# Values of an attention head in fp32r: which operand is stationary

## The chip, the cores and the metric

One Trainium2 chip, a program on all 8 of its cores (two dies of four). Each core computes 128 of the 1024 tokens from its own copy of the weights; the cores exchange nothing. The time is that of the slowest core, in device microseconds (us).

## The reference, cut to what matters

One decoder layer in float32: 1024 tokens, model width 1024. After a normalisation there are 16 heads of width 64: 8 of forgetting attention ("fox", over all 1024 keys) and 8 of dilated attention. Then come an output product, cross-attention to 256 memory tokens, and an MLP of width 4096. For a head of the first kind:

```
s = einsum('bqhd,bkhd->bhqk', qblk, k) * scale          # 128 queries x 1024 keys
s = s + (cblk[..., :, None] - c[:, :, None, :])         # forgetting bias, then causal mask
p = softmax(s, axis=-1)
y = einsum('bhqk,bkhd->bqhd', p, v)                     # 128 queries x 64
...
x = x + concat(A, B) @ w_out
x = x + CrossAttn(RMSNorm(x), RMSNorm(mem))
x = x + relu(RMSNorm(x) @ w_up)^2 @ w_down
```

The change is to the last product of a head, `p` times `v`.

## The kernel before, in words

**Precision.** A float32 operand `a` is split into two fp32r parts, `a_hi` (a copy written as fp32r, by ScalarE) and `a_lo = a - a_hi` (by VectorE). A product is the sum of high x high, high x low and low x high, accumulated in PSUM: three matmuls of fp32r. Plain fp32 matmuls, which the profile shows as two passes each, stand where no split was made.

**One head.** For head u, TensorE forms the scores in `psS[u % 2]` (`scores`, L724), VectorE adds the mask and finds the row extreme ("max"), ScalarE takes the exponential into `S` with its row sum ("exp"), TensorE transposes `S` by blocks of 128 keys (`prob_transposes`, L740), ScalarE copies the transposed probabilities as high parts and VectorE subtracts for the low parts ("pT"). They lie in `pT_hl[:, b, 0, :]` (high) and `pT_hl[:, b, 1, :]` (low), 128 keys on the partitions by 128 queries. The values are split likewise ("v"): `v_hl[:, b, 0:64]` high, `[64:128]` low. Fox heads (0 to 7) have 8 blocks of keys, dilated ones (8 to 15) 6.

**Values before.** `prob_values` (L746) makes, per block, one matmul: the 128 columns of `v_hl` stationary, the 256 columns of `pT_hl` moving. The result in `psO[:, u % 2, 0:256]` has 128 partitions (64 of the high values, 64 of the low) by 256 columns (128 queries with high, 128 with low probabilities): four quadrants. VectorE adds the two column halves ("add", L1424, into `y_parts`), and `fold_output` (L758) multiplies `y_parts` as stationary operand with `fold`, two identities on top of each other, which adds the two partition halves and turns the result to queries by 64. VectorE scales that by the reciprocal of the row sum ("y", L1428 and L1431).

**Order.** Each engine runs a list written out by hand. On TensorE, head u is: the first half of the key products of a pair of heads three steps ahead (`key_products`, L707, 12 matmuls), the fold of head u - 1, the transposes of head u, the other 12 key products, the scores of head u + 1, the values of head u. From head 13 on, key products of the memory (`xk_unit`, L774) stand in place of the key products. After head 15 follow `xk_unit(3)` with the last fold in its middle, and the transposes of `y`. ScalarE and VectorE walk `attention_events` (L127). There the "y" of head u - 1 stands ahead of "pT" of head u up to u = 12 and behind it from u = 13.

**Waits around the change.** The values of head u wait for `v_ready`, for the low probabilities (`pT_dve`), and for the scaled output of head u - 2 (`y_out`), since `psO` has two places. The exponential of head u waits for `y_out` too.

**DMA.** SyncE issues the weights in the order of their use, each as soon as its place is free; the later weights (from `xk` unit 3 on) wait for the last key products of the heads.

Of the kernel before, what the change touches and what calls it, by code (L numbers as in the profile page):

```python
# [23 lines left out]
P = 128  # L24
T = 1024
D = 1024
KT = D // P
TT = T // P
HALF = 512
# [3 lines left out]
HEAD = 64  # L33
HEADS = 16
# [92 lines left out]
def attention_events():  # L127
    ev = []
    highs = {2 * p - 5: [("w hi", U_K + p)] for p in range(3, PAIRS)}
    highs |= {8: [("mT hi", 0), ("mT hi", 1), ("mT hi", 2)], 10: [("mT hi", 4), ("mT hi", 5), ("mT hi", 6)]}  # L130
    highs[9] += [("mT hi", 3)]
    highs |= {11: [("w hi", U_XK), ("mT hi", 7)]} | {u: [("w hi", U_XK + u - 11)] for u in range(12, HEADS)}
    for u in range(HEADS):
        lows = [(kind.replace("hi", "lo"), n) for kind, n in highs.get(u - 1, [])]
        ev.append(("max", u))
        if u:
            ev.append(("add", u - 1))
        if u >= 9:
            ev += lows
        if u + 2 < 2 * PAIRS:  # L140
            ev.append(("K", u + 2))
        ev += [("exp", u), ("v", u)]
        if u < 9:
            ev += lows
        if u == 0:
            ev += [("w", U_K + 2), ("pT", u), ("K twice", u + 2)]
        elif u < 13:
            ev += [("K twice", u + 2), ("y", u - 1), ("pT", u)]
        else:
            ev += [("K twice", u + 2)] * (u == 13) + [("pT", u), ("y", u - 1)]  # L150
        if u >= 14:
            ev.append(("xk", u - 14))
        ev += highs.get(u, [])
        if u + 3 < 2 * PAIRS:
            ev.append(("Ks", u + 3))
    ev.append(("add", HEADS - 1))
    return ev + [("w lo", U_XK + 4), ("y", HEADS - 1)]


# [35 lines left out]
def hybrid_layer(nc, x, xT_tiles, mem, memT, g_mix, w_in, b_forget, w_out, g_xattn, g_mem, w_xq, w_xk, w_xv, w_xo,  # L195
                 g_mlp, w_up, w_down, g_final, ident_c, causal_c, dilated_c, bias_k_c, bias_q_c, out):
    f32, f32r = mybir.dt.float32, mybir.dt.float32r
    ALU, ACT, AX = mybir.AluOpType, mybir.ActivationFunctionType, mybir.AxisListType
# [14 lines left out]
    def at(name, shape, dt, kb):  # L213
        return nc.alloc_sbuf_tensor_at(name, shape, dt, offset=base + int(kb * KB))
# [10 lines left out]
    y = at("y", [P, D], f32, 115)  # L225
# [6 lines left out]
    S = at("S", [P, T], f32, 173)  # L232
    v_hl = at("v_hl", [P, TT, 2 * HEAD], f32r, 177)
    pT_hl = at("pT_hl", [P, TT, 2, P], f32r, 181)
    fold = at("fold", [P, HEAD], f32, 114.75)
    y_parts = at("y_parts", [P, P], f32, 140.25)

    xT = [at(f"xT{i}", [P, T], f32, 92 + 4 * i) for i in range(3)]
    x_nat = [at(f"x_nat{i}", [P, D], f32, 104 + 8 * i) for i in range(2)]
# [37 lines left out]
    ident = at("ident", [P, P], f32, 205)  # L277
    smalls = iter(205.5 + i / 16 for i in range(32))

    def small(name, n, rows=P):  # L280
        return at(name, [rows, n], f32, next(smalls))
# [3 lines left out]
    row_min, row_sum, row_inv = small("row_min", 2), small("row_sum", 2), small("row_inv", 2)  # L285
# [94 lines left out]
    with ExitStack() as ctx:  # L380
        def sem(name):
            return ctx.enter_context(nc.semaphore(name))
# [3 lines left out]
        psO = ctx.enter_context(nc.psum_tensor("psO", [P, 2, HALF], f32))  # L386
# [33 lines left out]
        qk_done, max_done, exp_done, tr_done, pv_done, y_out = (  # L420
            sem(s) for s in ("qk_done", "max_done", "exp_done", "tr_done", "pv_done", "y_out"))
        pT_act, pT_dve = sem("pT_act"), sem("pT_dve")
        v_hi, v_ready, fold_set, y_added, y_folded = (sem(s) for s in ("v_hi", "v_ready", "fold_set", "y_added", "y_folded"))

        turned, turned_hi, turned_lo = sem("turned"), sem("turned_hi"), sem("turned_lo")
        res_done, xg_done, qscale_done = sem("res_done"), sem("xg_done"), sem("qscale_done")
# [36 lines left out]
        def bank(g):  # L463
            return fox_banks[g] if g < G_VA else psG[g % 2][:]
# [136 lines left out]
        def _(pe):  # L601
# [87 lines left out]
            for i in range(TT + MT):  # L689
                dst = psS[0][:, tile(i)] if i < TT else psS[1][:, tile(i - TT)]  # L690
                mm = nc.tensor.matmul(dst, ones[:], diag[:, i, :], start=True, stop=True)
# [3 lines left out]
            for half in range(2):  # L695
# [3 lines left out]
                for k in range(KT):  # L699
                    nc.tensor.matmul(bank(g)[:], gate_hl[:, k * GATE_STEP:k * GATE_STEP + P], hT_hi[:, k, cs], start=(k == 0), stop=False)  # L700
                    mm = nc.tensor.matmul(bank(g)[:], gate_hl[:, k * GATE_STEP:k * GATE_STEP + P], hT_lo[:, k, cs], start=False, stop=(k == KT - 1))
# [44 lines left out]
            def prob_values(u):  # L746

                pe.wait_ge(v_ready, u + 1)
                pe.wait_ge(pT_dve, 2 * (u + 1))
                if u >= 2:  # L750
                    pe.wait_ge(y_out, u - 1)
                n = blocks_of(u)
                for b in range(n):
                    mm = nc.tensor.matmul(psO[:, u % 2, 0:2 * P], v_hl[:, b, :], pT_hl[:, b, :, :].rearrange("p s t -> p (s t)"),  # L754
                                          start=(b == 0), stop=(b == n - 1))
                mm.then_inc(pv_done, 1)

            def fold_output(u):  # L758

                if u == 0:  # L760
                    pe.wait_ge(fold_set, 1)
                pe.wait_ge(y_added, u + 1)
                nc.tensor.matmul(psO[:, u % 2, HALF - HEAD:HALF], y_parts[:], fold[:], start=True, stop=True).then_inc(y_folded, 1)

            def before_turn(q):
                return 12
# [7 lines left out]
            def xk_unit(i, k0=0, k1=KT):  # L774

                g, n = G_XK + i, UNIT["xk", i]
                if k0 == 0:
                    pe.wait_ge(*g_free(g))
                    pe.wait_ge(*lo_ready(n))
                    if i == 0:  # L780
                        pe.wait_ge(mT_lo_done, KT)
                w_h, w_l = part_hi(n)
                for k in range(k0, k1):
                    ks = tile(k)
                    nc.tensor.matmul(bank(g)[:, 0:N_MEM], w_h[:, ks], mT_hi[:, k, :], start=(k == 0), stop=False)  # L785
                    nc.tensor.matmul(bank(g)[:, 0:N_MEM], w_h[:, ks], mT_lo[:, k, :], start=False, stop=False)  # L786
                    mm = nc.tensor.matmul(bank(g)[:, 0:N_MEM], w_l[:, ks], mT_hi[:, k, :], start=False, stop=(k == KT - 1))
                if k1 == KT:
                    mm.then_inc(g_done, 1)
# [23 lines left out]
            for p in range(PAIRS):  # L813
                col = pair_col(p, HALF, 0)
                mm = nc.tensor.transpose(psS[0][:, tile(p)], q_rows[:, col:col + P], ident[:])
# [8 lines left out]
            for u in range(HEADS):  # L824
                ahead = u + 3 < 2 * PAIRS
                if ahead:
                    key_products(u + 3, 0, before_turn(u + 3))
                if u >= 13:
                    xk_unit(u - 13, 0, 4)
                if u:  # L830
                    fold_output(u - 1)
                prob_transposes(u)
                if ahead:
                    key_products(u + 3, before_turn(u + 3), 3 * KT)
                if u >= 13:
                    xk_unit(u - 13, 4, KT)
                if u + 1 < HEADS:
                    scores(u + 1)
                prob_values(u)

            xk_unit(3, 0, 4)
            fold_output(HEADS - 1)
            xk_unit(3, 4, KT)
            pe.wait_ge(y_out, HEADS)
            for k in range(KT):
                mm = nc.tensor.transpose(psS[0][:, tile(k)], y[:, tile(k)], ident[:])
# [19 lines left out]
            for half in range(2):  # L868
                for part in range(2):
                    if half == 0:  # L870
                        pe.wait_ge(turned_lo, 2 + part)
                    j = 4 * half + 2 * part
# [402 lines left out]
        def _(dve):  # L1275
            chained = [0]

            def link(instruction):

                chained[0] += 1  # L1280
                instruction.then_inc(chain, 1)
                dve.wait_ge(chain, chained[0])
# [20 lines left out]
            for ev in first_events() + attention_events() + last_events():  # L1303
                kind, i = ev[0], ev[1] if len(ev) > 1 else None
# [65 lines left out]
                    nc.vector.tensor_scalar(neg_hi[:], cum_hi[:, OWN:T].bitcast(f32), -1.0, None, ALU.mult).then_inc(forget_dve, 1)  # L1370
                    nc.vector.tensor_scalar(neg_lo[:], cum_lo[:, OWN:T].bitcast(f32), -1.0, None, ALU.mult).then_inc(forget_dve, 1)
                elif kind == "qT":
                    nc.vector.tensor_tensor(fold[:], ident[:, 0:HEAD], ident[:, HEAD:P], ALU.add).then_inc(fold_set, 1)
                    for h in range(2):
                        dve.wait_ge(q_hi, h + 1)
                        src = psS[0][h * HEAD:(h + 1) * HEAD, :].rearrange("d (p t) -> d p t", t=P)
# [1 line left out]
                elif kind == "K":  # L1378
                    p, g = i // 2, G_K + i
# [10 lines left out]
                elif kind == "Ks":  # L1390
                    g, (tok, _cols) = G_K + i, chunk_of(i)
                    n = tok.stop - tok.start
# [17 lines left out]
                elif kind == "v":  # L1410
                    v, n = (v_fox, TT) if i < HEADS // 2 else (v_dil, DIL_BLOCKS)
                    dve.wait_ge(v_hi, i + 1)
                    low(v_hl[:, 0:n, HEAD:2 * HEAD], v[:, :, i % 8 * HEAD:(i % 8 + 1) * HEAD], v_hl[:, 0:n, 0:HEAD], v_ready)
                elif kind == "pT":
                    for half, (b0, b1) in enumerate(((0, 4), (4, blocks_of(i)))):
                        dve.wait_ge(pT_act, 2 * i + half + 1)
                        low(pT_hl[:, b0:b1, 1, :], psS[i % 2][:, b0 * P:b1 * P].rearrange("p (k t) -> p k t", t=P),
                            pT_hl[:, b0:b1, 0, :], pT_dve)
                elif kind == "add":

                    dve.wait_ge(pv_done, i + 1)
                    if i:
                        dve.wait_ge(y_folded, i)
                    nc.vector.tensor_reduce(y_parts[:], psO[:, i % 2, 0:2 * P].rearrange("p (s t) -> p t s", t=P), AX.X, ALU.add).then_inc(y_added, 1)  # L1424
                elif kind == "y":
                    j = slice(i % 2, i % 2 + 1)
                    dve.wait_ge(exp_done, i + 1)
                    link(nc.vector.reciprocal(row_inv[:, j], row_sum[:, j]))  # L1428
                    dve.wait_ge(y_folded, i + 1)
                    col = pair_col(i // 2, HALF, 0) + i % 2 * HEAD  # L1430
                    nc.vector.tensor_scalar(y[:, col:col + HEAD], psO[:, i % 2, HALF - HEAD:HALF], row_inv[:, j], None, ALU.mult).then_inc(y_out, 1)  # L1431
                elif kind == "yT":
                    dve.wait_ge(turned_hi, 1)
                    low(yT_lo[:], quarters(psS[0][:]), yT_hi[:], turned_lo)
# [5 lines left out]
                elif kind in ("xT", "oT"):  # L1440
                    half = ev[-1]
                    dve.wait_ge(turned_hi, {("xT", 0): 2, ("xT", 1): 6}.get((kind, i), 4) + half)
                    j, ks = 1 if kind == "oT" else 0, slice(4 * half, 4 * half + 4)
# [147 lines left out]
```

## Time and profile before

| | |
|---|---|
| median of the runs | 414.87 us |
| profiled execution | 415.51 us, span 413.6 us on its slowest core (410.9 to 413.6 us on all) |
| TensorE busy | 402.3 us, 97% |
| VectorE, ScalarE busy | 292.1 and 288.7 us |
| HBM traffic | 80.19 MB read, 196 GB/s over the span |
| heads (scores to values) | about 120 to 231 us of the span |
| output product to MLP | about 247 to 405 us |

A busy time counts an engine from start to end of its instructions; matmuls overlap, and their ends are modelled, so TensorE's busy share is an upper bound of its use. The pace of matmuls, the distance from one start to the next, is read from the chain of waits (which lists consecutive pieces with their times) or from the start times.

### The profile page before, as it was taken

The numbers are of one execution on the slowest core, as the hardware profiler recorded it, in microseconds if no ns is written. First come the engines' busy times: TensorE is split into PE (matmuls) and PEld (weight loads), VectorE is DVE, ScalarE is ACT, GpSimd is POOL, SyncE is SP. The second block draws the span as 40 slices with busy tenths as digits, with TensorE's granted clock in tenths as the row PEclk, the third lists the DMA queues.
The fourth block names the chain that finished last, engine by engine and source line by source line (L and its number), as shares of the span: only waits on it lengthen the run. The fifth ranks groups of instructions, "written<-read, shape, count | busy, mean of one in ns | idle before, by whom it ended". The sixth has DMA issues, their size and how long they took to land.

```text
span 413.6 us, 5757 instructions; the slowest of 8 cores (410.9 to 413.6 us)
## 1 busy us (share of the span) xinstructions
PE 402.3 (97%) x2110; PEld 346.1 (84%) x2110; DVE 292.1 (71%) x442; ACT 288.7 (70%) x435; POOL 23.5 (6%) x19
## 2 busy tenths in 40 slices
PE   8999999999999999999999999999998999999994
PEld 8887878888788888999999998788876878888883
DVE  2545622347758667889998859894478899988784
ACT  3645767456658766979986655785484999888752
POOL 1000000005310201210200000000000000000000
PEclk9999999999999999999999999999999999999999
DMA  6999636923265101043119999999999799999801
GB/s 142 250 182 256 223 127 201 278 60 100 59 155 148 51 4 54 20 138 105 53 60 263 286 221 314 286 302 305 337 338 305 252 293 323 324 321 314 321 27 51
DMA packets 57939, 81.16 MB, mean 196 GB/s; under 512 B 6264, under 2 KB 31176, under 8 KB 57768
## 3 DMA queue, kind: packets, MB, share of 16 engines
q1 hardware_dynamic: 57784, 80.73, 66.0%
q8 instruction: 17, 0.28, 0.3%
q0 software_dynamic: 128, 0.07, 0.1%
q14 instruction: 10, 0.08, 0.1%
HBM read 80.19 MB, written 0.89 MB: 196 GB/s over the span
## 4 chain that ended last, share of the span: by engine, by line
PE 75%; DMA 8%; DVE 6%; SPq 4%; ACT 4%; issue 2%; ACTq 0%; DVEq 0%
PE psG L720 18%; PE psO L974 9%; PE psG L617 4%; PE psG L618 4%; PE psG L619 4%; DMA xT<-in_xT 4%; DVE w_lo L1285 3%; PE psO L754 3%; PE psS L743 3%; PE psG L958 3%; PE psG L960 3%; PE psG L959 3%; DMA x_nat<-in_x 2%; PE psG L785 2%; PE psG L786 2%
## 5 line engine op out<-in xcount | busy, mean ns | idle before, releaser
L1285 DVE TENSOR_TENSOR w_lo<-raw,w_hi 128x1024 fp32r<-128x1024 f32 (+1 forms) x119 | 139.4, 1210 | 41.0 <-ACT w_hi L1022 40.6
L1022 ACT ACTIVATE w_hi<-raw 128x1024 fp32r<-128x1024 f32 (+1 forms) x127 | 128.7, 1047 | 33.4 <-DMA raw<-in_w_in 19.6
L720 PE MATMUL psG<-hT_hi,w_hi 128*128 128x512 f32 (+1 forms) x128 | 46.9, 366 | 0.4 <-ACT q_rows L1022 0.4
L720 PE MATMUL psG<-hT_hi,w_lo 128*128 128x512 f32 (+1 forms) x128 | 45.7, 357 | 0.0
L720 PE MATMUL psG<-hT_lo,w_hi 128*128 128x512 f32 (+1 forms) x128 | 45.6, 356 | 0.0
L1261 POOL TENSOR_TENSOR w_lo<-raw,w_hi 128x1024 fp32r<-128x1024 f32 x8 | 20.1, 2516 | 167.1 <-ACT w_hi L1022 167.0
L1127 ACT ACTIVATE k_hh<-k_scaled 64x512 fp32r<-64x512 f32 (+1 forms) x32 | 18.0, 564 | 15.8 <-DVE k_scaled L1396 15.4
L720 PEld LDWEIGHTS psG<-hT_hi,w_hi 128*128 128x128 f32 x128 | 24.1, 188 | 3.0 <-ACT q_rows L1022 0.8
L720 PEld LDWEIGHTS psG<-hT_hi,w_lo 128*128 128x128 f32 x128 | 24.0, 188 | 2.6
L720 PEld LDWEIGHTS psG<-hT_lo,w_hi 128*128 128x128 f32 x128 | 24.1, 188 | 2.2
L958 PE MATMUL psG<-w_hi,aT_hi 128*128 128x512 f32 x64 | 25.1, 392 | 0.0
L960 PE MATMUL psG<-w_hi,aT_lo 128*128 128x512 f32 x64 | 24.9, 390 | 0.0
L959 PE MATMUL psG<-w_lo,aT_hi 128*128 128x512 f32 x64 | 24.9, 390 | 0.0
L1285 DVE TENSOR_TENSOR pT_hl<-psS,pT_hl 128x512 fp32r<-128x512 f32 (+1 forms) x32 | 18.4, 618 | 8.2 <-ACT pT_hl L1022 8.1
L1384 DVE TENSOR_TENSOR k_lb<-k_scaled,k_hh 64x512 fp32r<-64x512 f32 (+1 forms) x32 | 20.6, 644 | 2.9 <-ACT k_hh L1127 2.7
L618 PE MATMUL psG<-w_lo,hT_hi 128*128 128x512 f32 x56 | 21.8, 389 | 0.0
L617 PE MATMUL psG<-w_hi,hT_hi 128*128 128x512 f32 x56 | 21.8, 389 | 0.0
L619 PE MATMUL psG<-w_hi,hT_lo 128*128 128x512 f32 x56 | 21.8, 389 | 0.0
L1141 ACT ACTIVATE S<-S,row_min 128x1024 f32<-128x1024 f32 (+1 forms) x16 | 16.3, 1020 | 5.7 <-DVE row_min L1407 5.2
L974 PE MATMUL psO<-w_hi,sqT_hi 128*128 128x512 f32 x56 | 18.0, 403 | 0.6 <-DVE sqT_lo L1285 0.6
L1309 DVE SCALAR_TENSOR_TENSOR hT_lo<-xT,mix_gain,hT_hi 128x512 fp32r<-128x512 f32 x16 | 11.6, 748 | 9.9 <-ACT hT_hi L1022 9.9
L785 PE MATMUL psG<-mT_hi,w_hi 128*128 128x256 f32 x64 | 18.5, 289 | 0.0
(240 smaller groups left out, 915.7 us busy)
## 6 DMA issues: line engine op xcount, KB each, us to landing
raw<-in_w_up SPq DMA_DIRECT2D x32, 512.0 KB, 12.4
raw<-in_w_down SPq DMA_DIRECT2D x32, 512.0 KB, 13.6
raw<-in_w_in SPq DMA_DIRECT2D x23, 512.0 KB, 7.0
xT<-in_xT SPq DMA_DIRECT2D x16, 256.0 KB, 8.6
x_nat<-in_x SPq DMA_DIRECT2D x8, 512.0 KB, 6.5
raw<-in_w_out SPq DMA_DIRECT2D x8, 512.0 KB, 12.5
raw<-in_w_xv SPq DMA_DIRECT2D x8, 512.0 KB, 15.4
raw<-in_w_xq SPq DMA_DIRECT2D x8, 512.0 KB, 18.1
```

What stands on the lines that cost most here:

```text
L617: nc.tensor.matmul(bank(g)[:], hi[:, k, tok], w_h[:, cs], start=starts, stop=False)
L618: nc.tensor.matmul(bank(g)[:], hi[:, k, tok], w_l[:, cs], start=False, stop=False)
L619: mm = nc.tensor.matmul(bank(g)[:], lo[:, k, tok], w_h[:, cs], start=False, stop=ends)
L720: mm = nc.tensor.matmul(dst, w[:, tile(k)], h[:, k, tok], start=(r == 0), stop=(r == 3 * KT - 1))
L785: nc.tensor.matmul(bank(g)[:, 0:N_MEM], w_h[:, ks], mT_hi[:, k, :], start=(k == 0), stop=False)
L958: nc.tensor.matmul(bank(g)[:], aT_hi[0][:, k, :], w_h[:, cs], start=(k == 0), stop=False)
L959: nc.tensor.matmul(bank(g)[:], aT_hi[0][:, k, :], w_l[:, cs], start=False, stop=False)
L960: mm = nc.tensor.matmul(bank(g)[:], aT_lo[0][:, k, :], w_h[:, cs], start=False, stop=(k == KT - 1))
L974: mm = nc.tensor.matmul(psO[:, half, :], a[f % 2][:, j, :], w[:, half * HALF:(half + 1) * HALF], start=(f == 0 and j == 0 and i == 0), sto ...
L1022: nc.scalar.activation(dst, src, ACT.Copy, scale=scale).then_inc(done, 1)
L1285: nc.vector.tensor_tensor(dst, src, hi.bitcast(f32), ALU.subtract).then_inc(done, 1)
L1384: e = nc.vector.tensor_tensor(k_lb[a][h][0:HEAD, cols], src, k_hh[a][h][0:HEAD, cols].bitcast(f32), ALU.subtract)
```

## The change: what it does

Per block, the high probabilities become stationary and `v_hl` (128 columns) moves, giving high x high and high x low in 128 columns; then the low probabilities become stationary and the 64 columns of high values move, adding into the first 64 columns. Queries are on the partitions at once, so the quadrant sum and the fold (with `fold`, `y_parts`, and three semaphores) go. VectorE scales the upper half into `y_low`, then scales the lower half and adds `y_low` to it in one instruction. The product of low with low parts is no longer formed.

```diff
@@ attention_events
         ev.append(("max", u))
-        if u:
-            ev.append(("add", u - 1))
...
-    ev.append(("add", HEADS - 1))
     return ev + [("w lo", U_XK + 4), ("y", HEADS - 1)]
@@ hybrid_layer
-    fold = at("fold", [P, HEAD], f32, 114.75)
-    y_parts = at("y_parts", [P, P], f32, 140.25)
+    y_low = at("y_low", [P, HEAD], f32, 140.25)
...
-        v_hi, v_ready, fold_set, y_added, y_folded = (sem(s) for s in ("v_hi", "v_ready", "fold_set", "y_added", "y_folded"))
+        v_hi, v_ready = sem("v_hi"), sem("v_ready")
@@ prob_values
                 for b in range(n):
-                    mm = nc.tensor.matmul(psO[:, u % 2, 0:2 * P], v_hl[:, b, :], pT_hl[:, b, :, :].rearrange("p s t -> p (s t)"),
-                                          start=(b == 0), stop=(b == n - 1))
+                    nc.tensor.matmul(psO[:, u % 2, 0:P], pT_hl[:, b, 0, :], v_hl[:, b, :], start=(b == 0), stop=False)
+                    mm = nc.tensor.matmul(psO[:, u % 2, 0:HEAD], pT_hl[:, b, 1, :], v_hl[:, b, 0:HEAD], start=False, stop=(b == n - 1))
                 mm.then_inc(pv_done, 1)
-
-            def fold_output(u):
-
-                if u == 0:
-                    pe.wait_ge(fold_set, 1)
-                pe.wait_ge(y_added, u + 1)
-                nc.tensor.matmul(psO[:, u % 2, HALF - HEAD:HALF], y_parts[:], fold[:], start=True, stop=True).then_inc(y_folded, 1)
@@ TensorE's order
-                if u:
-                    fold_output(u - 1)
                 prob_transposes(u)
...
-            xk_unit(3, 0, 4)
-            fold_output(HEADS - 1)
-            xk_unit(3, 4, KT)
+            xk_unit(3)
             pe.wait_ge(y_out, HEADS)
@@ VectorE, "qT"
-                    nc.vector.tensor_tensor(fold[:], ident[:, 0:HEAD], ident[:, HEAD:P], ALU.add).then_inc(fold_set, 1)
@@ VectorE, "add" and "y"
-                elif kind == "add":
-
-                    dve.wait_ge(pv_done, i + 1)
-                    if i:
-                        dve.wait_ge(y_folded, i)
-                    nc.vector.tensor_reduce(y_parts[:], psO[:, i % 2, 0:2 * P].rearrange("p (s t) -> p t s", t=P), AX.X, ALU.add).then_inc(y_added, 1)
                 elif kind == "y":
                     j = slice(i % 2, i % 2 + 1)
                     dve.wait_ge(exp_done, i + 1)
                     link(nc.vector.reciprocal(row_inv[:, j], row_sum[:, j]))
-                    dve.wait_ge(y_folded, i + 1)
+                    dve.wait_ge(pv_done, i + 1)
                     col = pair_col(i // 2, HALF, 0) + i % 2 * HEAD
-                    nc.vector.tensor_scalar(y[:, col:col + HEAD], psO[:, i % 2, HALF - HEAD:HALF], row_inv[:, j], None, ALU.mult).then_inc(y_out, 1)
+                    link(nc.vector.tensor_scalar(y_low[:], psO[:, i % 2, HEAD:P], row_inv[:, j], None, ALU.mult))
+                    nc.vector.scalar_tensor_tensor(y[:, col:col + HEAD], psO[:, i % 2, 0:HEAD], row_inv[:, j], y_low[:],
+                                                   ALU.mult, ALU.add).then_inc(y_out, 1)
```

## Rows read from the trace of the kernel before

**Rows 1.** The page: span, part 1 (busy us, share, instructions), granted clock by slices.

```profile
span 413.6 us, 5757 instructions; the slowest of 8 cores (410.9 to 413.6 us)
...
PE 402.3 (97%) x2110; PEld 346.1 (84%) x2110; DVE 292.1 (71%) x442; ACT 288.7 (70%) x435; POOL 23.5 (6%) x19
...
PEclk9999999999999999999999999999999999999999
```

**Rows 2.** Stretches: length; PE, PEld, DVE, ACT, POOL busy; granted clock, DMA share, GB/s.

```profile
130.40:180.00 49.60, 49.60 (x294) 44.55 (x293) 36.90 (x71) 36.49 (x60) 7.22 (x3) 1.00 0.16 45
180.00:231.00 51.00, 50.41 (x369) 49.63 (x368) 45.96 (x104) 44.11 (x87) 4.82 (x2) 1.00 0.49 133
231.00:247.00 16.00, 16.00 (x136) 16.00 (x135) 10.93 (x16) 8.70 (x9) 0.00 (x0) 1.00 0.99 265
...
305.00:340.00 35.00, 33.07 (x150) 26.04 (x149) 30.46 (x33) 28.74 (x38) 0.00 (x0) 1.00 0.89 283
```

**Rows 3.** Waits of PE, whole span: line, releaser: us in total, times, longest.

```profile
PE psS L860 <- DVE X L1456: 1.3, 2, 1.1
...
PE psO L974 <- DVE sqT_lo L1285: 0.6, 1, 0.6
...
PE psO L754 <- issue: 0.6, 2, 0.4
...
PE psG L617 <- DVE w_lo L1285: 0.2, 1, 0.2
```

**Rows 4.** Groups of PE by shape: count | busy us, mean ns | idle before.

```profile
L720 PE MATMUL psG<-hT_hi,w_hi 128*128 128x352 f32 x64 | 21.3, 333 | 0.0
...
L754 PE MATMUL psO<-pT_hl,v_hl 128*128 128x256 f32 x112 | 16.1, 283 | 0.6 <-issue 0.6
L743 PE MATMUL psS<-ident,S 128*128 128x128 f32 x112 | 15.1, 275 | 0.0
...
L763 PE MATMUL psO<-fold,y_parts 128*128 128x64 f32 x32 | 5.3, 246 | 0.0
```

**Rows 5.** Groups of weight loads by shape.

```profile
L754 PEld LDWEIGHTS psO<-pT_hl,v_hl 128*128 128x128 f32 x112 | 14.9, 189 | 1.7 <-issue 0.9
L743 PEld LDWEIGHTS psS<-ident,S 128*128 128x128 f32 x112 | 12.7, 147 | 0.5 <-ACT S L1141 0.5
```

**Rows 6.** The chain that ended last: start us, us, what (three stretches).

```profile
83.70 2.25 PE psS L691 x20
...
130.67 0.95 PE psO L754 x8
131.62 2.73 PE psG L720 x12
134.36 0.17 PE psO L763 x2
134.53 0.88 PE psS L743 x8
...
279.28 1.73 PE psS L885 x8
```

**Rows 7.** Single instructions of PE and PEld around a fold: start us, us, engine, line.

```profile
134.20 0.22 PE L763 MATMUL psO<-fold,y_parts 128*128 128x64 f32 x1
...
134.25 0.27 PE L763 MATMUL psO<-fold,y_parts 128*128 128x64 f32 x1
...
134.25 0.26 PEld L743 LDWEIGHTS psS<-ident,S 128*128 128x128 f32 x2
...
134.36 0.39 PE L743 MATMUL psS<-ident,S 128*128 128x128 f32 x2
```

**Rows 8.** Groups of DVE by shape, 130.4 to 231 us.

```profile
L1424 DVE TENSOR_REDUCE y_parts<-psO 128x128 f32<-128x256 f32 x15 | 6.3, 420 | 0.1
...
L1431 DVE TENSOR_SCALAR y<-psO,row_inv 128x64 f32<-128x64 f32 x15 | 4.3, 284 | 0.5
...
L1388 DVE SCALAR_TENSOR_TENSOR mT_lo<-mT,m_gain,mT_hi 128x256 fp32r<-128x256 f32 x8 | 3.9, 533 | 0.0
```

## The prediction

> **What bounds the kernel now.** The page's first part, with its row of clocks, comes first: TensorE is busy for 97% of the span, VectorE for 71%, and TensorE's granted clock has a 9 in every slice, the 2.4 GHz level [rows 1]. Next the stretches: in the two that hold the sixteen heads, 130.4 to 231 us, PE is busy 49.60 of 49.60 us and 50.41 of 51.00 us, while VectorE is busy 36.90 and 45.96 us [rows 2]. Then PE's waits: 2.7 us in these four lines, 0.6 of it at the line to be changed [rows 3]. A busy PE is no PE at its peak, though, so the price of the change is not in busy shares but in how far apart one matmul starts from the next; that is read from the chain of waits, where an entry's time over its count is a pace. There the old values of a head take 0.95 us for 8 blocks, 119 ns a block, the key products 2.73 us for 12, 227 ns for 512 columns, and the transposes of the probabilities 0.88 us for 8, 110 ns for 128 columns [rows 6]. All lie on the chain back to back, so TensorE time added here is added to the span until something later gives it back.
>
> What comes later is nearly as tight on two sides: from 231 us on the DMA engines are busy 0.99 and 0.89 of two stretches [rows 2], and PE waits there for little.
>
> **What the change does to TensorE.** The sixteen heads have 8 x 8 + 8 x 6 = 112 blocks [rows 4]. Before, a block is one weight load (128 columns of values, high and low) and one matmul of 256 columns. After, it is two loads (the high and the low probabilities, 128 columns each) and two matmuls, of 128 and of 64 columns. Moving columns fall from 256 to 192 a block; loads double.
>
> No row shows an fp32r matmul with fewer than 256 moving columns (the shapes are 512, 448, 352 and 256; [rows 4] has two of them), so the price has to be bounded.
>
> *By columns alone.* 227 ns at 512 and 119 ns at 256 make 0.42 ns a column and 11 ns for each matmul: 65 and 38 ns, 103 ns a block, 16 ns less than before.
>
> *By weight loads.* The transposes move just 128 columns, also behind a load of 128 each, and still come at 110 ns [rows 6], where columns alone would make 65. In [rows 7] the first of these loads begins at 134.25 us, as the matmul ahead of it starts, and its own matmul comes at 134.36; so a load costs about 110 ns when the matmul ahead is short. The transposes' loads have shorter records than the values' (147 against 189 ns, [rows 5]), so 110 is the lower bound, and the upper is the 119 ns at which these same fp32r tiles, load and matmul, come today. Two matmuls a block: 220 to 238 ns.
>
> *As full fp32.* Matmuls of plain fp32 are issued as two passes. L691 takes 2.25 us for 20 passes of 128 columns, 225 ns a product; L885 takes 1.73 us for 8 passes of 256, 432 ns a product or 1.69 ns a column [rows 6]. 192 columns at 1.69 ns are 324 ns a block; 225 ns and the fold's 170 ns for its 64 columns make 395 ns, the upper end.
>
> I take 238 ns. The tiles are the ones of L754 with their roles exchanged, their loads have its 189 ns and not the transposes' 147, and it is the nearest row by type. So 238 - 119 = 119 ns more a block, times 112: **+13.3 us**. With 220 ns it is 101 ns, +11.3 us.
>
> The Trainium skill, "TensorE: Matmul & The Clock Gate", section "LDWEIGHTS (loading the stationary operand)", lets a load take its columns over 1.2 GHz, 107 ns here, whatever the moving side does. Priced so, as an estimate from that page, a block is 214 ns and the term +10.6 us; the 110 ns of the trace lies close to it.
>
> **The folds.** Each of the 16 fold products takes 0.17 us on the chain, two passes [rows 6]; the loads after it hide behind the key product ahead of it as its own did. Gone: 16 x 0.17 = **-2.7 us**. Its wait for the quadrant sum showed no time.
>
> **VectorE.** Each head loses a reduction of 420 ns (15 of the 16 stand in [rows 8]). The scaling of 64 columns, 284 ns, stays in another form, and one scalar-tensor-tensor of 64 columns is added. That form takes 533 ns at 256 columns, the upper bound; the lower is the 284 ns of the scaling. So VectorE's time a head changes by -0.14 to +0.11 us and a link; in 180 to 231 us it has 5 us free [rows 2]. I cost it at nothing: what hides it is the TensorE time of a head, which grows. If that cover were gone, 16 x 0.11 = 1.8 us would show. The scaling now waits for the values rather than the fold. For heads 0 to 11 the values ended long before; behind that wait stand the low probabilities of the next head, which PE needs. For heads 12 to 14 it stands after them. After the last head the key products of the memory, 24 matmuls of about 120 ns, cover it. The sum that stood ahead of the low probabilities goes, so PE's 0.6 us at L754 [rows 3] should shrink. No DMA is issued, moved or removed, and neither SP's nor POOL's queue is passed.
>
> **What is given back.** The stream of later weights is freed by the last key products, ahead of the values of head 12, when 64 + 24 = 88 of the 112 blocks are done. So 79% of the delay moves that stream with it; the rest, some 2.3 us, gives the DMA a head start, worth at most the 2.7 us that PE waits [rows 3]. I take **-1.0 us**, with 0 and -2.7 as ends.
>
> **Sum.** The profiled execution took 415.5 us (span 413.6 and 1.9 around it), 0.6 above the median of the runs. 415.5 + 13.3 - 2.7 - 1.0 = 425.1; less 0.6 it is **424.5 us**, +2.3%. With the lower load price, 11.3 us, and 2.7 us given back it is 421; with nothing given back 425.5.
>
> **Rivals.**
> *Short fp32r matmuls run like full fp32.* For it: one column a cycle is shown from 256 columns upward only, and every shorter product that is no transpose, L691 and L763, costs as plain fp32. Against it: 512 and 256 columns lie on one line, with no sign of a bend. A block is 324 to 395 ns, 205 to 276 more, +23.0 to +30.9 us; less 2.7, 1.0 and 0.6 that gives 434 to 442 us. I take the lower end, 434 to 438, since L885 shows the plain cost per column.
>
> *The load of the low half hides (not slower).* In [rows 7] the fold's second pass starts 0.05 us after its first, though it has a load of its own. If loads can run ahead like that behind the 128-column matmul, a block is 110 + 55 = 165 ns: 46 more, +5.2 us, so 415.5 + 5.2 - 2.7 - 1.0 - 0.6 = 416.4 us. It decides below about 225 ns a block, where the total falls within 2%. Against it: the transposes right behind show no such gain at 128 columns, and both passes of the fold have the same stationary tile, where here two tiles alternate. The Trainium skill, same page, section "Back-to-back issue gap", states 81 ns a matmul for sustained pairs of load and 128-column matmul; by that, an estimate, a block is 162 ns and the total about the same 416. The 110 ns of the transposes speaks against it.
>
> *Only columns count.* 16 ns less a block, -1.8 us, and the folds: 415.5 - 1.8 - 2.7 - 0.6 = 410 us. The 110 ns speaks against it.
>
> **How the numbers follow.** Two per cent, about what a measurement of this kernel can tell from no change, is 8.3 us: 423.2. Chances: the forecast 0.47 (421 to 425.5, three quarters of it above 423.2), full fp32 0.36, the hidden load 0.10, columns 0.07. Slower by over 2%: 0.36 + 0.35 = 0.71. Faster by over 2% needs 406.6, under every case: 0.02. Within 2%: 0.27. The range takes the forecast and the lower part of the full-fp32 case, 420 to 438; outside lie the two cheap cases, 0.17, and the dear end. The forecast's own range is 421 to 425.5.
>
> **What would show it.** In the chain after, the 16 matmuls for the values of a head with 8 blocks: 1.9 us in all is the forecast, 2.6 us or more full fp32, 1.3 us a hidden load, 0.8 us columns alone. The records tell passes too: 224 matmuls on the two lines if each is one instruction, more if plain fp32. The folds' 0.17 us are gone, and the key products stay at 2.73 us for 12. VectorE's busy time changes by under 3 us. PE's waits between 231 and 405 us should fall, not rise. I am wrong if a block is outside 220 to 238 ns, or if it is inside and the span grows by over 13 us (a new wait, at the scaled halves first) or under 6 us (more given back).

## The result, and the profile after

The changed kernel takes 423.8 us against 415.0 us: ratio 1.020, interval 1.018 to 1.022. The forecast was 424.5 us. The times are medians of four runs each, the ratio is of the fast runs alone (one slow run of each kernel, 435.5 and 474.9 us, is left out). The sign, the size and the bound (weight loads) held; the terms of the sum were off in both directions and partly cancelled.

Read in the order of the prediction: the first rows are the page's span and busy times, the second the groups of TensorE and of its weight loads by shape (count | busy us, mean ns | idle before).

```profile
span 421.0 us, 5900 instructions; the slowest of 8 cores (419.2 to 421.0 us)
...
PE 409.1 (97%) x2190; PEld 353.7 (84%) x2190; DVE 291.9 (69%) x441; ACT 289.0 (69%) x435; POOL 23.4 (6%) x19
```

```profile
L751 PE MATMUL psO<-v_hl,pT_hl 128*128 128x64 f32 x112 | 25.4, 246 | 0.0
L750 PE MATMUL psO<-v_hl,pT_hl 128*128 128x128 f32 x112 | 25.2, 296 | 0.5 <-issue 0.4
...
L751 PEld LDWEIGHTS psO<-v_hl,pT_hl 128*128 128x128 f32 x112 | 21.5, 192 | 0.3
L750 PEld LDWEIGHTS psO<-v_hl,pT_hl 128*128 128x128 f32 x112 | 21.5, 192 | 1.2 <-issue 0.9
```

TensorE is as busy as before, 97% [rows 1], of a longer span: the share alone could not have told the price. The groups say what became of [rows 4]: 112 matmuls became 224, each one record. A short fp32r matmul has one record here, where the 16 plain fp32 folds had 32 [rows 4]. VectorE's total is unchanged (292.1 before, 291.9 after).

The chain that ended last, for one head of 8 blocks (start us, us, what), beside [rows 6]:

```profile
129.58 0.06 PE psO L750
129.64 0.08 PE psO L751
129.72 0.14 PE psO L750
129.86 0.08 PE psO L751
...
131.20 0.08 PE psO L751
131.29 2.81 PE psG L716 x12
134.10 0.88 PE psS L739 x8
```

The 16 matmuls go from 129.58 to 131.29, 1.71 us, where 8 took 0.95 us. Twelve key products and eight transposes stand as before, with 0.08 us of the last load counted to the key products, and no fold stands between them; with the 0.08 us the values take 1.79 us, 224 ns a block. A pair is 0.14 + 0.08 = 0.22 us, but the split is misleading: the 64-column matmul starts soon after its partner, and the next 128-column one late. The starts of the loads show the pace (the same stretch; start us, us, engine, line):

```profile
129.42 0.19 PEld L751 LDWEIGHTS psO<-v_hl,pT_hl 128*128 128x128 f32 x1
129.53 0.19 PEld L750 LDWEIGHTS psO<-v_hl,pT_hl 128*128 128x128 f32 x1
129.64 0.19 PEld L751 LDWEIGHTS psO<-v_hl,pT_hl 128*128 128x128 f32 x1
129.75 0.19 PEld L750 LDWEIGHTS psO<-v_hl,pT_hl 128*128 128x128 f32 x1
129.86 0.19 PEld L751 LDWEIGHTS psO<-v_hl,pT_hl 128*128 128x128 f32 x1
129.98 0.19 PEld L750 LDWEIGHTS psO<-v_hl,pT_hl 128*128 128x128 f32 x1
```

One load begins every 0.11 us (0.56 us for five, 0.112 each), whether it precedes 64 or 128 moving columns.

Where the time went is seen from the first and last start of the value matmuls (duration min/median/max, first and last start us). Before, then after:

```profile
L754 PE MATMUL psO<-pT_hl,v_hl x112: 277/282/357, 130.5 to 231.2; 128*128 128x256 f32 x112
```

```profile
L750 PE MATMUL psO<-v_hl,pT_hl x112: 223/306/308, 129.4 to 238.7; 128*128 128x128 f32 x112
...
L751 PE MATMUL psO<-v_hl,pT_hl x112: 242/246/248, 129.5 to 238.8; 128*128 128x64 f32 x112
```

This stretch, called the heads' stretch below, grew from 100.7 to 109.4 us: +8.7 us, which is the whole result. It repeats well: on the eight cores it is 100.6 to 100.8 us before and 109.3 to 109.4 us after. The two spans differ by 7.4 us only, because the first value matmul came at 130.5 us before and at 129.4 us after, and that start varies from core to core in both profiles (127.9 to 130.5 and 127.7 to 129.4 us). What follows the stretch took 413.6 - 231.2 = 182.4 us before and 421.0 - 238.8 = 182.2 us after; the last of the 16 folds stood there, at 232.9 us, and the other 15 inside the stretch.

### The profile page after: what moved, and what is told of

Same layout as the page of the kernel before. It is cut to its first block, busy times and chain, and to the rows that moved or that the text cites. A ratio compares the mean times of both kernels' runs of the same rounds, so it can differ in the third digit from the quotient of the medians.

```text
span 421.0 us, 5900 instructions; the slowest of 8 cores (419.2 to 421.0 us)
## 1 busy us (share of the span) xinstructions
PE 409.1 (97%) x2190; PEld 353.7 (84%) x2190; DVE 291.9 (69%) x441; ACT 289.0 (69%) x435; POOL 23.4 (6%) x19
## 4 chain that ended last, share of the span: by engine, by line
PE 86%; DVE 5%; ACT 3%; DMA 2%; issue 2%; SPq 0%; ACTq 0%; DVEq 0%
PE psG L716 18%; PE psO L959 9%; PE psG L613 4%; PE psG L615 4%; PE psG L614 4%; PE psO L750 4%; DVE w_lo L1270 3%; PE psS L739 3%; PE psG L943 3%; PE psG L945 3%; PE psG L944 3%; PE psO L751 2%; PE psG L774 2%; PE psG L776 2%; PE psG L775 2%
## 5 line engine op out<-in xcount | busy, mean ns | idle before, releaser
L716 PE MATMUL psG<-hT_hi,w_hi 128*128 128x512 f32 (+1 forms) x128 | 47.9, 374 | 0.5 <-ACT q_rows L1007 0.5
L716 PE MATMUL psG<-hT_hi,w_lo 128*128 128x512 f32 (+1 forms) x128 | 45.8, 357 | 0.0
L716 PE MATMUL psG<-hT_lo,w_hi 128*128 128x512 f32 (+1 forms) x128 | 45.6, 356 | 0.0
L716 PEld LDWEIGHTS psG<-hT_hi,w_hi 128*128 128x128 f32 x128 | 24.1, 188 | 3.1 <-ACT q_rows L1007 1.0
L716 PEld LDWEIGHTS psG<-hT_hi,w_lo 128*128 128x128 f32 x128 | 24.0, 188 | 2.6
L716 PEld LDWEIGHTS psG<-hT_lo,w_hi 128*128 128x128 f32 x128 | 24.2, 189 | 2.2
L750 PE MATMUL psO<-v_hl,pT_hl 128*128 128x128 f32 x112 | 25.2, 296 | 0.5 <-issue 0.4
L751 PE MATMUL psO<-v_hl,pT_hl 128*128 128x64 f32 x112 | 25.4, 246 | 0.0
L750 PEld LDWEIGHTS psO<-v_hl,pT_hl 128*128 128x128 f32 x112 | 21.5, 192 | 1.2 <-issue 0.9
L1007 ACT ACTIVATE pT_hl<-psS 128x512 fp32r<-128x512 f32 (+1 forms) x32 | 15.7, 542 | 9.1 <-PE psS L739 9.1
```

Source lines behind the costliest of these rows:

```text
L716: mm = nc.tensor.matmul(dst, w[:, tile(k)], h[:, k, tok], start=(r == 0), stop=(r == 3 * KT - 1))
L750: nc.tensor.matmul(psO[:, u % 2, 0:P], pT_hl[:, b, 0, :], v_hl[:, b, :], start=(b == 0), stop=False)
L751: mm = nc.tensor.matmul(psO[:, u % 2, 0:HEAD], pT_hl[:, b, 1, :], v_hl[:, b, 0:HEAD], start=False, stop=(b == n - 1))
L1007: nc.scalar.activation(dst, src, ACT.Copy, scale=scale).then_inc(done, 1)
```

## The experiments

The four kernels of the first group ran on a chip where the granted clock fell after the heads (0.88 to 0.91 from 330 us in their profiles; for the kernel before, beside them, the record has the mean alone, 0.93 to 0.97). So their total times are not compared; their heads' stretches are, where the granted clock was 1.00 from 126 to 230 us in all four.

**The changed kernel again.** No edit.

> The changed kernel once more, beside the others of this call: 423.8 us, 1.020 of the kernel before, a block of values at 0.223 us. Every theory expects the same.

Its heads' stretch is the reference of this group:

```profile
L750 PE MATMUL psO<-v_hl,pT_hl x112: 223/306/308, 133.6 to 242.9; 128*128 128x128 f32 x112
```

Two stretches of it (length; PE, PEld, DVE, ACT, POOL busy; granted clock, DMA share, GB/s) show the heads at full clock and the end below it:

```profile
126.00:180.00 54.00, 54.00 (x320) 47.53 (x319) 37.60 (x69) 38.42 (x61) 7.15 (x3) 1.00 0.20 55
...
330.00:425.00 95.00, 94.81 (x408) 78.23 (x408) 78.98 (x77) 76.35 (x90) 0.00 (x0) 0.91 0.81 262
```

**Same loads, more columns.** The low probabilities move all the values.

```
-  mm = matmul(psO[:, u % 2, 0:HEAD], pT_hl[:, b, 1, :], v_hl[:, b, 0:HEAD], ...)
+  mm = matmul(psO[:, u % 2, 0:P], pT_hl[:, b, 1, :], v_hl[:, b, :], ...)
```

> The second matmul of a block moves all 128 columns of values instead of 64 (the product of low with low parts comes back): 256 moving columns in two loads. If the weight loads set the pace, a block stays at 0.223 us and the time at that of the changed kernel, within 0.5 us. If moving columns set it (0.42 ns each), a block gains 27 ns and the time 3.0 us.

Its second matmul, first and last start, and two of its loads:

```profile
L751 PE MATMUL psO<-v_hl,pT_hl x112: 272/275/280, 132.9 to 242.2; 128*128 128x128 f32 x112
```

```profile
133.18 0.19 PEld L750 LDWEIGHTS psO<-v_hl,pT_hl 128*128 128x128 f32 x1
133.29 0.19 PEld L751 LDWEIGHTS psO<-v_hl,pT_hl 128*128 128x128 f32 x1
```

From the first L750 at 132.8 to 242.2 it is 109.4 us, the changed kernel's. Columns by themselves would have added 3.0 us; they added nothing, and the distance of loads stayed at 0.11 us.

**Same columns, one load more.** The same 256 columns and products, in three matmuls.

```
-  mm = matmul(psO[:, u % 2, 0:HEAD], pT_hl[:, b, 1, :], v_hl[:, b, 0:HEAD], ...)
+  matmul(psO[:, u % 2, 0:HEAD], pT_hl[:, b, 1, :], v_hl[:, b, 0:HEAD], ...)
+  mm = matmul(psO[:, u % 2, HEAD:P], pT_hl[:, b, 1, :], v_hl[:, b, HEAD:P], ...)
```

> The same 256 columns and the same products as with two loads of 128 columns, in three matmuls of 128, 64 and 64 columns, so three loads. If loads set the pace, a block is 3 x 0.112 = 0.335 us and the time 112 x 0.112 = 12.5 us above the changed kernel, 436.3 us. If columns and a fixed 11 ns a matmul set it, 112 x 0.038 = 4.3 us above, 428. If the low half's load hides behind the 128-column matmul, the third costs about 55 ns, 6 us.

First start of its first matmul and last start of its third:

```profile
L750 PE MATMUL psO<-v_hl,pT_hl x112: 222/305/308, 134.0 to 255.3; 128*128 128x128 f32 x112
```

```profile
L752 PE MATMUL psO<-v_hl,pT_hl x112: 276/277/278, 134.1 to 255.5; 128*128 128x64 f32 x112
```

121.5 us: 12.1 us more than with two loads and exactly the same arithmetic (expected 12.5; columns and a fixed cost 4.3; a hidden load 6). Three loads of one block and the next, the second and third of the same tile:

```profile
134.33 0.19 PEld L751 LDWEIGHTS psO<-v_hl,pT_hl 128*128 128x128 f32 x1
134.44 0.19 PEld L752 LDWEIGHTS psO<-v_hl,pT_hl 128*128 128x128 f32 x1
134.55 0.19 PEld L750 LDWEIGHTS psO<-v_hl,pT_hl 128*128 128x128 f32 x1
```

This pair settles that the count of loads with their matmuls is the price, not the columns. Every matmul here has a load of its own (2190 and 2190 on the page), so a fixed cost of the same size for each matmul, whatever its load, is not told apart from the load by these runs.

**One load.** Only the high probabilities are multiplied.

```
-  matmul(psO[:, u % 2, 0:P], pT_hl[:, b, 0, :], v_hl[:, b, :], start=(b == 0), stop=False)
-  mm = matmul(psO[:, u % 2, 0:HEAD], pT_hl[:, b, 1, :], v_hl[:, b, 0:HEAD], ...)
+  mm = matmul(psO[:, u % 2, 0:P], pT_hl[:, b, 0, :], v_hl[:, b, :], start=(b == 0), stop=(b == n - 1))
```

> The product with the low probabilities is left out (this part of the result is not computed): one load and one matmul of 128 columns a block. If loads set the pace, a block is 0.112 us and the time 12.5 us below the changed kernel, 411.3 us, that is 3.6 us below the kernel before: the folds (2.7) and 7 ns a block. If a short fp32r matmul were dear by itself and the 64-column one cheap, the gain would be less than half of that, under 6 us.

```profile
L750 PE MATMUL psO<-v_hl,pT_hl x112: 222/275/301, 133.0 to 232.6; 128*128 128x128 f32 x112
```

99.6 us, 9.8 less than the changed kernel and not 12.5. The matmul costs what was expected: four loads stand 0.11 us apart. The rest went into waits. Those of its weight loads from 126 to 245 us are (line, releaser: us in total, times, longest):

```profile
PEld psS L739 <- ACT S L1125: 2.1, 6, 0.5
PEld psO L750 <- issue: 1.5, 4, 0.5
PEld psG L773 <- DVE kx L1418: 0.5, 2, 0.3
```

These are 4.1 us; the changed kernel has 1.3 us of such waits in its heads. So TensorE covers the other engines here by a small margin only: make it 10 us faster and ScalarE's exponentials, above all, show (2.1 us; for 1.5 us the profile names no releaser).

**The folds alone.** The kernel before without its 16 fold products; VectorE scales a quadrant in place of the folded sum, so the result is incomplete.

```
-                if u:
-                    fold_output(u - 1)
...
-                    dve.wait_ge(y_folded, i + 1)
+                    dve.wait_ge(y_added, i + 1)
-  tensor_scalar(y[...], psO[:, i % 2, HALF - HEAD:HALF], row_inv[:, j], None, ALU.mult)
+  tensor_scalar(y[...], psO[:, i % 2, 0:HEAD], row_inv[:, j], None, ALU.mult)
```

> The kernel before with the 16 fold products left out (the quadrants are not folded, VectorE scales one of them): the other half of the change by itself. The chain's 0.17 us a fold expects -2.7 us, ratio 0.9935. If the folds hid behind other work, no change.

Ratio 0.993 (0.990 to 0.996), -2.9 us; the heads' stretch is 98.7 us, 2.0 less than before:

```profile
L754 PE MATMUL psO<-pT_hl,v_hl x112: 278/282/357, 130.0 to 228.7; 128*128 128x256 f32 x112
```

The folds did stand on the path. The time's interval (1.5 to 4.3 us) holds the 2.7 us. The stretch has 15 of the folds, 2.6 us at 0.17 each, and gave 2.0. In the first heads, where TensorE does not wait, a fold is worth more: from the values of one head to those of the next it is 8.42 us before (130.67 in [rows 6] to 139.09) and 8.23 us without the fold, 0.19 us less. Before, then two lines without the folds:

```profile
139.09 0.95 PE psO L754 x8
```

```profile
130.12 0.95 PE psO L754 x8
...
138.35 0.95 PE psO L754 x8
```

In later heads part of that is lost to waits: those of the weight loads from 126 to 245 us grew from 1.4 to 1.9 us.

**VectorE's sum kept.** The changed kernel with a reduction of the old size at the old place of "add".

```
+            ev.append(("add", u - 1))
...
+  elif kind == "add":
+      dve.wait_ge(pv_done, i + 1)
...
+      tensor_reduce(y_parts[:], mask[:, 0:2 * P].rearrange("p (s t) -> p t s", t=P), AX.X, ALU.add)
```

> The changed kernel with a reduction of 128 x 256 to 128 x 128 on VectorE again at its old place for each head (of a mask, its result unused), 0.42 us by 16 = 6.7 us of VectorE time. If TensorE covers VectorE, the time is that of the changed kernel, within 0.5 us. If VectorE's shorter work had paid for part of the change, up to 1.8 us more.

Ratio 1.020 (1.017 to 1.024), that of the changed kernel, and the heads' stretch is its 109.3 us too, from first to last start of the first value matmul:

```profile
L754 PE MATMUL psO<-v_hl,pT_hl x112: 223/306/308, 129.9 to 239.2; 128*128 128x128 f32 x112
```

These 6.7 us of VectorE's work are free as long as TensorE is the bound.

**A delay early, and a delay late.** 40 transposes of the identity ahead of the values of one head: head 2, or head 13.

```
+  for b in range(40 * (u == 2)):      # or u == 13
+      nc.tensor.transpose(psO[:, u % 2, 2 * P:3 * P], ident[:], ident[:])
```

> The changed kernel with 40 more transposes of the identity (110 ns each, 4.4 us, result unused) ahead of the values of head 2, long before the later weights' stream is freed. Every theory expects the whole delay: 4.4 us more than the changed kernel.

> The same 40 transposes ahead of the values of head 13, after the last key products have freed the stream of later weights. If a head start of the DMA is worth something, as the prediction took it, 1 to 2.7 us are given back: 1.7 to 3.4 us more than the changed kernel. If the later waits of TensorE are VectorE's and not the DMA's, nothing is given back: 4.4 us more.

The ratios are 1.029 (1.026 to 1.032) and 1.033 (1.029 to 1.037); 4.4 us on top of the changed kernel would be 1.031. The late delay was not given back: it came out no shorter than the early one. The first and last start of the first value matmul, for head 2 and for head 13:

```profile
L752 PE MATMUL psO<-v_hl,pT_hl x112: 223/306/308, 130.2 to 243.9; 128*128 128x128 f32 x112
```

```profile
L752 PE MATMUL psO<-v_hl,pT_hl x112: 223/306/308, 130.1 to 243.7; 128*128 128x128 f32 x112
```

Both stretches are 4.3 to 4.4 us longer than the 109.3 of L750 after. What follows is 426.3 - 243.9 = 182.4 us for the early delay. In the profile of the late one the other seven cores have 182.2 to 182.5 us behind the same start; the slowest core alone, with 430.1 us, has 186.4 us, and TensorE waits there 2.9 us for the last square parts (`sqT_lo`), where the early delay's has 0.7. That one core's loss is not explained here. No core shows a gain from a head start.

**Value matmuls between the key products.** The changed kernel, heads 0 to 11: one or two value matmuls after each of the 12 key products that follow them.

```
-                if ahead:
+                if u == 0:
                     key_products(u + 3, 0, before_turn(u + 3))
...
+  for r in range(slots):                      # 12
+      key_products(u + 4, r, r + 1)
+      for b, part in pieces[n * r // slots:n * (r + 1) // slots]:
+          mm = matmul(psO[:, u % 2, 0:width], pT_hl[:, b, part, :], v_hl[:, b, 0:width], ...)
```

> The changed kernel with the value matmuls of heads 0 to 11 dealt out between the 12 key products that follow them (512 or 352 columns each), one or two behind each. If a load can only run behind the one matmul just ahead of it, a short matmul holds up the next load wherever it stands: a matmul costs the longer of its columns and the next load, the sum is the same, and the time that of the changed kernel within 0.7 us. If TensorE could load further ahead, the loads would hide behind the long key products and a block would fall from 0.223 towards the 0.103 us of its columns: 8 x 0.97 + 4 x 0.73 = up to 10.7 us less, 413 us.

Ratio 1.025 (1.021 to 1.029), 2 us slower than the changed kernel. Loads of key products (L716) and of values (L755) in turn:

```profile
131.15 0.19 PEld L716 LDWEIGHTS psG<-hT_lo,w_hi 128*128 128x128 f32 x1
131.26 0.19 PEld L755 LDWEIGHTS psO<-v_hl,pT_hl 128*128 128x128 f32 x1
131.50 0.19 PEld L716 LDWEIGHTS psG<-hT_hi,w_lo 128*128 128x128 f32 x1
```

A value matmul behind a key product has its load hidden, but then the key product's own load takes the time beside it: 131.15 to 131.26, the same 0.11 us. Together the pair takes 0.35 us, where 0.227 + 0.112 make 0.34. This is what is expected if a load can run only behind the one matmul just ahead of it; loading further ahead, worth up to 10.7 us, does not show. The 2 us more come from elsewhere: the weight loads from 126 to 245 us wait 3.7 us in all, where the changed kernel's wait 1.3, and the largest of these waits is new:

```profile
PEld psG L716 <- issue: 2.5, 7, 0.6
```

All 7 stand between the scores and the first key product behind them, and the profile names no releaser.

**A cheaper fold.** The kernel before with one transpose for a fold, and VectorE scaling and adding the halves; first for all heads, then for heads 0 to 10.

```
-  matmul(psO[:, u % 2, HALF - HEAD:HALF], y_parts[:], fold[:], start=True, stop=True)
+  transpose(psO[:, u % 2, HALF - P:HALF], y_parts[:], ident[:])      # second run: if u <= 10
...
```

> The kernel before with each fold made as one transpose of the quadrant sums (128 columns, one pass, about 110 ns) in place of the two-pass product (165 ns), and the two halves scaled and added by VectorE as in the changed kernel. If TensorE's time adds up, 16 x 0.06 = 0.9 us less than before, ratio 0.998; if VectorE's extra instruction shows instead, 0.3 us each, up to 4 us more.

> The kernel before with the fold made as one transpose for heads 0 to 10 only; the last five heads, where TensorE waits for VectorE, keep the two-pass product and VectorE's single scaling. The heads' part of the span should be 0.4 to 0.8 us shorter than before on every core (0.07 us a head in the first seven), ratio 0.998 to 0.999. If VectorE's extra instruction shows in the first heads too, no gain.

The first: 1.002 (1.000 to 1.004), no gain. The second: 0.999 (0.996 to 1.002), not told from no change. Their heads' stretches:

```profile
L754 PE MATMUL psO<-pT_hl,v_hl x112: 274/282/357, 131.1 to 231.9; 128*128 128x256 f32 x112
```

```profile
L755 PE MATMUL psO<-pT_hl,v_hl x112: 278/282/357, 130.4 to 230.8; 128*128 128x256 f32 x112
```

100.8 and 100.4 us against 100.7 before. With transposes in all heads, weight loads in the last heads wait 0.5 us for VectorE's `kx`, a wait that the second run does not have; sparing those heads leaves 0.3 us. No version tried that computes the whole product is shown to beat the kernel before.

## Why the prediction came out

**The load term was taken at the wrong end.** The bounds were 220 to 238 ns a block; measured is 223 to 224 ns, two loads of 112 ns. So the term is 112 x (224 - 119) = 11.8 us, not 13.3. The step that failed is the choice: "their loads have its 189 ns and not the transposes' 147, and it is the nearest row by type". The recorded duration of a load (192 ns now) is not its cost in a stream; the transposes, the one row of before where loads visibly set the pace, were the right row at 110 ns. The 119 ns of [rows 6] was the pace of 256 columns, which are longer than a load. The Trainium skill, "TensorE: Matmul & The Clock Gate", section "LDWEIGHTS (loading the stationary operand)", gives 107 ns for 128 columns. The 112 ns here lies 5 ns above it; that 64 or 128 moved columns make no difference is what the experiments show, and all the loads compared have 128 columns.

**The folds.** Taken at -2.7 us; alone they gave 2.0 us of stretch and 2.9 us of time. Within the changed kernel a head of 8 blocks went from 8.42 to 9.06 us (129.58 above to 138.64):

```profile
138.64 0.06 PE psO L750
```

That is 0.64 us more, where 8 x 105 ns make 0.84, so leaving out the fold was worth 0.20 us, near the 0.19 measured by itself. 15 folds at 0.19 us leave 8.9 of the 11.8 us for the stretch, against 8.7 measured. The term stands, a little small at 0.17 us a fold.

**Nothing was given back.** The prediction took -1.0 us for a head start of the DMA and made its worth the waits of [rows 3]. That step failed. Those waits are for VectorE's residual sum and low parts, and they are still there (TensorE's waits after the change, same columns as [rows 3]):

```profile
PE psS L845 <- DVE X L1436: 1.2, 2, 1.1
...
PE psO L959 <- DVE sqT_lo L1270: 0.7, 1, 0.7
...
PE psG L613 <- DVE w_lo L1270: 0.2, 1, 0.2
```

The stretch behind the heads shrank by 0.2 us, which the last fold's 0.17 to 0.19 accounts for, and the late delay passed on in full. The prediction also had PE's waits between 231 and 405 us falling: they are 2.1 us before and after. A DMA share of 0.99 did not mean that TensorE was waiting for data.

**VectorE at nothing** was right: the added instruction takes 284 ns, VectorE's total is unchanged, and 6.7 us more of work changed no time.

**The sum**, with the terms as measured in the heads of 8 blocks: 415.0 + 11.8 - 16 x 0.19 = 423.8, against 423.8. The forecast's 424.5 had 1.5 us too much for loads, 0.3 us too little for the folds and 1.0 us given back that was not, so part of the agreement is luck.

**The rivals.** Full fp32 fell with the records (224 matmuls, a block at 0.22 us and not 0.32). The hidden load fell with the pair of two and three loads: 12.1 us for the third load, not 6. What spoke for it is not explained away. The fold's second load starts at 134.20 us and the next load, in [rows 7], at 134.25, so by the starts of loads, too, this one cost 0.05 us:

```profile
134.20 0.19 PEld L763 LDWEIGHTS psO<-fold,y_parts 128*128 128x128 f32 x1
```

The prediction's reason for setting it aside was that both passes of the fold have the same stationary tile. That alone does not make a load cheap: in the run with three loads the second and third have one tile, and stand 0.11 us apart. The fold is plain fp32 and the values are fp32r; no run tests whether that is the reason. The Trainium skill's 81 ns a pair ("TensorE: Matmul & The Clock Gate", section "Back-to-back issue gap") does not hold for these fp32r operands: 112 ns measured. Columns alone fell with the same pair.

## What to carry to other kernels

Price a run of short fp32r matmuls by their weight loads: in these runs each costs the longer of its moving columns and the next load (112 ns for 128 columns), and putting them between long matmuls did not help (2 us slower). Choose the stationary operand so that there are fewer loads, each with enough moving columns to last as long as a load (256 were enough here), even if part of the product is waste. Here the second load cost 105 ns a block and saved one fold of 0.17 to 0.19 us a head, so by these numbers the fold is the cheaper choice from two blocks a head on; this is an estimate, as all heads had 6 or 8. Read such a pace from the starts of the loads, not from the durations or the starts of the matmuls.

## What was not expected of the hardware

A 64-column and a 128-column fp32r matmul, each behind a load of 128 columns, cost the same, 112 ns, to within the trace's resolution. The second load of a plain fp32 fold, with 64 moving columns, was followed by the next load after 0.05 us, for a reason that no run here shows.
